# Row operations, weight splits and column steps of VectorE between attention two and the last feed-forward, in another order

## The chip, the cores and the metric

One core of one Trainium2 chip runs the whole kernel. The metric is the device time of one execution in microseconds (us). Three runs of the kernel before gave 1888.83, 1890.31 and 1890.93 us; their median is 1890.31 us. Everything is in float32, split for the matrix products as told below.

## The reference, cut to what matters

The reference computes three blocks over 512 tokens of width 1024: a differential attention layer with a feed-forward, a state-space layer with a feed-forward, and a third block with a convolution branch, a second attention and a convolutional feed-forward. The change lies in the third block, between its attention and its feed-forward:

```python
attn_l = attend_blocked(q_nope_l, q_rope_l, ...)
conv_l = conformer_conv(u_l, conv_dw_w, conv_dw_b, conv_ln_g, conv_ln_b)   # silu(layer_norm(dwconv(..)))
y_l = merge_groups(conv_l, attn_l, w_o, b_o)                # concat(conv, attn) @ w_o + b_o
x_mid = layer_norm(ALPHA * x + g1 * y_l, ln1_g, ln1_b)
f_l = conv_ffn(x_mid * (1 + sc2) + sh2, w_up, ffn_dw_w, ffn_dw_b, w_down, b_down)
x = layer_norm(ALPHA * x_mid + g2 * f_l, ln2_g, ln2_b)
```

`g1`, `sh2`, `sc2` and `g2` are rows of 1024 numbers that depend on the condition `c` (product plus bias). `conv_ffn` multiplies by `w_up`, runs a convolution over three neighbouring tokens, and multiplies by `w_down`.

## The kernel before, in words

**Products in three passes.** Each float32 operand is split into a high part of reduced precision and the rest. A product is then three TensorE matmuls (`three`, lines 444 to 446). The weights come in 272 units of 128 x 1024. SyncE loads them into a buffer `raw` of two slots (line 375); a load of unit u waits until unit u-2 has been split. ScalarE writes the high part WH (`hi`, line 1109), VectorE the rest WL (`lo`, line 1642: WL = raw - WH, two inputs in SBUF). WH and WL have four slots, so `hi` of unit u also waits until TensorE has used unit u-4.

**All queues are written out by hand.** Each engine executes its list in order; semaphores tie them. There is no planner: where a step stands in an engine's list is its priority.

**From attention two to the feed-forward.** After the last attention step VectorE sums the four convolution channels (`added`, lines 2358 to 2362), TensorE sums over partitions with a matrix of ones (L1031), VectorE subtracts the mean (L2368), ScalarE squares (L1585), TensorE sums again (L1046), ScalarE takes the root (L1588), VectorE inverts it (L2376), multiplies (L2379) and, after ScalarE's Silu (L1593), splits into XH and XL (L2383, L2385; these read ScalarE's output with a step of eight numbers, since tokens are stored by turns). Meanwhile TensorE multiplies by `w_o` in eight units, wo2+0 to wo2+7: columns 0 to 511 take units 0, 1, 3, 4 and columns 512 to 1023 units 2, 5, 6, 7; units 6 and 7 go tile by tile (128 tokens each), so that the first of the four tiles is ready first.

**The merge.** VectorE then has row operations (`merge_rows`, L2302 and L2303: row 1 = g1 + its bias, row 0 = b_o times row 1), `merge_biased` (L2307: h = ALPHA h + row 0, four tiles), and `merge(0, ...)`. There it multiplies each tile's product in PSUM by g1 into U (L2419). For columns 0 to 511 GpSimd adds U to h (L438); for columns 512 to 1023 VectorE does (L2423). `bn_stats` and `bn_aggr` (L1666, L1682) give mean and variance. ScalarE takes the root (L1462), VectorE inverts and forms a bias (L1688, L1693), and ScalarE normalizes columns 0 to 511 (L1468), then 512 to 1023 (L1470). Between the semaphores stand the `lo` of units wo2+4 to wo2+7 and of the first two units of `w_up` (up2+0, up2+1), and five small steps on 8 to 16 columns (L2441 to L2445) that fold gain, bias, scale and shift of the norm into two columns per feature tile.

**Turning into features.** TensorE transposes the normalized h (`normed_turned`, L506, sixteen for the first four feature tiles; `entry_turned`, L498, sixteen for the others). ScalarE applies scale and shift and writes to `tmp` (`scaled`, L1130). Tokens in h are stored by turns: row c of tile t, half q is token 8c + 4q + t. The convolution needs them in order, so `scaled` reads PSUM in the order stored and writes `tmp` with a step of eight numbers (`to_natural=True`). VectorE splits `tmp` into XH and XL (`split`, L1673 and L1676), one feature tile behind. `entry` then runs units up2+0 and up2+1 over the feature tiles, and the feed-forward goes on unit by unit. An earlier entry, of the state-space result into this block, has the same steps without the reordering (`scaled(t_x2, ...)`, also L1130).

Of the kernel before, what the change touches and what calls it, by code (L numbers as in the profile page):

```python
# [32 lines left out]
P = 128  # L33
# [56 lines left out]
def program(nc, io, out):  # L90
    stack = ExitStack()
    with stack:
# [170 lines left out]
        def psum(b):  # L263
            return PS[:, b, :]
# [100 lines left out]
        with nc.Block() as block:  # L365
# [75 lines left out]
            def _(pe):  # L441
# [36 lines left out]
                def chunk_by_tile(u0, k0, banks, xh, xl, kt=KD):  # L478

                    for t in range(NT):  # L480
# [9 lines left out]
                        if t < NT - 1:  # L490
                            m.then_inc(down_tile, 1)

                def entry_turned(ts, k, bank=4):

                    if k >= 4:
                        pe.wait_ge(ts.lo, ts.base + k - 3)
                    for t in range(NT):
                        m = pe.transpose(psum(bank + (ts.base + k) % 4)[:, t * P:(t + 1) * P], h[:, t, k * P:(k + 1) * P], ident[:, :])  # L498
                    m.then_inc(ts.turned, 1)

                def normed_turned(ts, layer_norm, bank):

                    for t in range(NT):
                        pe.wait_ge(norm_u, NT * layer_norm + t + 1)
                        for k in range(4):
                            m = pe.transpose(psum(bank + (ts.base + k) % 4)[:, t * P:(t + 1) * P], h[:, t, k * P:(k + 1) * P], ident[:, :])  # L506
                            if t == NT - 1:
                                m.then_inc(ts.turned, 1)

# [567 lines left out]
            def _(a):  # L1077
# [36 lines left out]
                        a.wait_ge(ts.turned, ts.turned_base + k + 1)  # L1114
                        nc.scalar.activation(XH[:, k, :], psum(bank + k % 4), ACT.Identity, scale=gain(k)).then_inc(ts.scaled, 1)

                def natural(x):

                    return x.rearrange("p (c q t) -> p t q c", t=NT, q=2)

                def scaled(ts, kt, scale, bias=0.0, n=512, to_natural=False, bank=0, banks=None, first=0):
                    for k in range(first, kt):
                        a.wait_ge(ts.turned, ts.turned_base + k + 1)
                        r = ts.base + k
                        if r >= 4:
                            a.wait_ge(ts.lo, r - 3)
                        o, i = tmp[:, r % 4, 0:n], psum(banks[k] if banks else bank + r % 4)[:, 0:n]
                        if to_natural:
                            o, i = natural(o), i.rearrange("p (t q c) -> p t q c", t=NT, q=2)
                        nc.scalar.activation(o, i, ACT.Identity, scale=scale(k),  # L1130
                                             bias=bias(k) if bias else 0.0).then_inc(ts.scaled, 1)

# [450 lines left out]
                for i in range(4):  # L1583
                    a.wait_ge(cl_dev, i + 1)
                    nc.scalar.activation(cl_t[:, i, :], Ca[:, i, :], ACT.Square).then_inc(cl_sq, 1)  # L1585
                a.wait_ge(a2_o, 4)
                a.wait_ge(cl_var, 1)
                nc.scalar.activation(rt2[:, :], psum(5), ACT.Sqrt, scale=1.0 / CC, bias=eps_ln[:, :]).then_inc(cl_rt, 1)  # L1588
# [5 lines left out]
                hi(UNITS["wo2"] + 4, 6)  # L1594
                for t in range(NT):
                    exit_tile(1, t)
                scaled(t_f2, KD, lambda k: MC[:, 1, 24 + k:25 + k], lambda k: MC[:, 1, 32 + k:33 + k], to_natural=True)
                hi(UNITS["up2"] + 2, 2)

                def up2(i, first=False):  # L1600
# [29 lines left out]
            def _(v):  # L1630
# [669 lines left out]
                def merge_rows(i, rows):  # L2300

                    step(v.tensor_tensor(rows[:, 1, :], rows[:, 1, :], rows[:, 2, :], ALU.add))  # L2302
                    step(v.tensor_tensor(rows[:, 0, :], rows[:, 0, :], rows[:, 1, :], ALU.mult))  # L2303
# [24 lines left out]
                def pair_low(p):  # L2328

                    v.wait_ge(t_cat.hi, t_cat.hi_base + p + 1)  # L2330
                    v.tensor_tensor(XL[:, p, :], OT[:, p, :], XH[:, p, :].bitcast(F32), ALU.subtract).then_inc(t_cat.lo, 1)
# [23 lines left out]
                def added(x, ready):  # L2355

                    ready(2)
                    order.after(v.tensor_tensor(csum[:, 0, :], x[0], x[1], ALU.add))
                    ready(4)
                    order.after(v.tensor_tensor(csum[:, 1, :], x[2], x[3], ALU.add))  # L2360
                    order.wait()
                    v.tensor_tensor(csum[:, 0, :], csum[:, 0, :], csum[:, 1, :], ALU.add).then_inc(cl_added, 1)

                v.wait_ge(cv_tap[0], 3 * CK)
                added([Ca[:, i, :] for i in range(4)], lambda i: v.wait_ge(cv_tap[1], CK - 1))
                v.wait_ge(cl_sum, 1)
                for i in range(4):
                    v.scalar_tensor_tensor(out=Ca[:, i, :], in0=psum(4), scalar=-1.0 / CC, in1=Ca[:, i, :], op0=ALU.mult, op1=ALU.add).then_inc(cl_dev, 1)  # L2368
# [1 line left out]
                added([cl_t[:, i, :] for i in range(4)], lambda i: v.wait_ge(cl_sq, i))  # L2370
                pair_high(3)
                pair_low(3)
                v.wait_ge(cl_rt, 1)
                rows = rb2[:, :, :].rearrange("p t q -> p (t q)")
                v.wait_ge(t_cat.turned, t_cat.turned_base + 4)
# [4 lines left out]
                for i in range(4):  # L2380
# [2 lines left out]
                    v.tensor_copy(jc(XH[:, 4 + i, :]), x).then_inc(cl_hi, 1)  # L2383
                    v.wait_ge(cl_hi, i + 1)
                    v.tensor_tensor(jc(XL[:, 4 + i, :]), x, jc(XH[:, 4 + i, :]).bitcast(F32), ALU.subtract).then_inc(cl_lo, 1)  # L2385
                lo(UNITS["wo2"] + 4)
                v.wait_ge(row1_in, 16 * 6)
                merge_rows(0, row1)
                lo(UNITS["wo2"] + 5)
                for t in range(NT):  # L2390
                    order.after(merge_biased(t))
                lo(UNITS["wo2"] + 6, 2)
                order.wait()

                def merge(i, u_last, rows):

                    if i:
                        merge_rows(i, rows)
                        step(v.scalar_tensor_tensor(out=rows[:, 0, :], in0=rows[:, 6, :], scalar=ALPHA, in1=rows[:, 0, :], op0=ALU.mult, op1=ALU.add))
                        for t in range(NT):  # L2400
                            m = v.scalar_tensor_tensor(out=h[:, t, :], in0=h[:, t, :], scalar=ALPHA, in1=rows[:, 5, :], op0=ALU.mult, op1=ALU.mult)
                        step(m)
                        for t in range(NT):
                            m = v.tensor_tensor(h[:, t, :], h[:, t, :], rows[:, 0, :], ALU.add)
                        step(m)
                    for c in range(2):
                        cs = slice(512 * c, 512 * (c + 1))
                        if c:
                            lo(UNITS["up2"] if i == 0 else UNITS["down2"] + 18, 2 + 2 * i)
                        else:  # L2410
                            if i:
                                lo(UNITS["down2"] + 11, 3)
                            v.wait_ge(unit_used, u_last[0])
                        for t in range(NT):
                            if c and t < NT - 1:
                                v.wait_ge(down_tile, 30 + 3 * i + t + 1)
                            elif c:
                                v.wait_ge(unit_used, u_last[1])
                            v.tensor_tensor(U[:, t, cs], psum(4 * (1 - c if i else c) + t), rows[:, 1, cs], ALU.mult).then_inc(m_tmp, 1)  # L2419
                            if not i and not c:  # L2420
                                continue
                            v.wait_ge(m_tmp, 8 * i + 4 * c + t + 1)
                            v.tensor_tensor(h[:, t, cs], h[:, t, cs], U[:, t, cs], ALU.add).then_inc(m_add, 1)  # L2423
                            if c and not i and t:
                                exit_tile(1, t - 1)
                            v.wait_ge(m_add, 4 * i + 4 * c * i + t + 1)
                            if c and i:
                                final_tile(t)
                            elif c:
                                aggregated(1, t)  # L2430
                                if t == NT - 1:
                                    exit_tile(1, t)
                            else:
                                stats(t, 0)
                                lo(UNITS["down2"] + 14 + t)
                        if not i and not c:
                            for t in range(NT):
                                v.wait_ge(cv_tap[1], CK - 1 + t + 1)
                                stats(t, 0)

                step(v.tensor_tensor(MC[:, 0, 24:40], MC[:, 0, 24:40], MB[:, 24:40], ALU.add))  # L2441
                step(v.tensor_scalar(MC[:, 0, 32:40], MC[:, 0, 32:40], 1.0, None, ALU.add))
                step(v.tensor_tensor(MC[:, 1, 32:40], MC[:, 1, 32:40], MC[:, 0, 32:40], ALU.mult))
                step(v.tensor_tensor(MC[:, 1, 32:40], MC[:, 1, 32:40], MC[:, 0, 24:32], ALU.add))
                step(v.tensor_tensor(MC[:, 1, 24:32], MC[:, 1, 24:32], MC[:, 0, 32:40], ALU.mult))  # L2445
                merge(0, (UNITS["wo2"] + 5, UNITS["wo2"] + 8), row1)
                split(t_f2, KD, x_hi, x_lo)
                lo(UNITS["up2"] + 2, 2)
# [120 lines left out]
```

## Time and profile before

| | |
|---|---|
| three runs | 1888.83, 1890.31, 1890.93 us |
| the profiled execution | 1887.34 us, its span 1885.6 us |
| TensorE (PE) busy | 1793.6 us, 95% of the span |
| VectorE (DVE) busy | 1297.1 us, 69% |
| ScalarE (ACT) busy | 780.9 us, 41% |
| GpSimd (POOL) busy | 47.2 us, 3% |
| mean granted TensorE clock | 0.98 of full speed |

The span is the traced stretch of that execution; 1.7 us of its time lie around it. All start times below count from the start of the span. A "pitch" is the time from one start to the next, shorter than an instruction's own duration where instructions overlap. The stretch that the change touches is 1450 to 1530 us; after it only the last feed-forward is left.

### The profile page before, as it was taken

How to read it: one execution, taken by the hardware profiler on the slowest of the kernel's cores; microseconds unless marked ns; L12 is line 12 of the kernel's file. 1: busy time of each engine (PE TensorE's matmuls, PEld its weight loads, DVE VectorE, ACT ScalarE, POOL GpSimd, SP SyncE). 2: the span in 40 equal slices, each digit the busy share in tenths (PEclk: the TensorE clock that was granted, in tenths of full speed). 3: DMA queues.
4: the chain of work that ended last, by engine and by line, in shares of the span. 5: the costliest groups of instructions: out<-in, count | busy, mean ns of one | idle time of the engine just before them, and what ended most of it. 6: DMA issues, size and time to landing. Idle time of an engine off the chain costs nothing.

```text
span 1885.6 us, 25465 instructions
## 1 busy us (share of the span) xinstructions
PE 1793.6 (95%) x9314; PEld 1439.7 (76%) x9314; DVE 1297.1 (69%) x2395; ACT 780.9 (41%) x1272; POOL 47.2 (3%) x39
## 2 busy tenths in 40 slices
PE   7998999999999991999999999999999899999998
PEld 6885578888888861888888788779755778888886
DVE  5867867866886669535654686458898967677465
ACT  5237854432343263434322332244687353333211
POOL 0000000000000000000000000000043100000000
PEclk9999999999999995999999999999999989999999
DMA  6320012354555479323444677224111222322532
GB/s 210 111 90 12 1 58 86 127 160 154 168 155 153 146 256 148 136 101 128 141 155 145 197 227 239 81 68 121 37 34 46 67 79 94 106 89 95 184 100 68
DMA packets 99927, 224.98 MB, mean 119 GB/s; under 512 B 19296, under 2 KB 48608, under 8 KB 99824
## 3 DMA queue, kind: packets, MB, share of 16 engines
q1 hardware_dynamic: 53520, 166.81, 29.1%
q10 hardware_dynamic: 46304, 56.77, 9.8%
q8 instruction: 67, 1.10, 0.2%
q14 instruction: 36, 0.29, 0.1%
HBM read 202.68 MB, written 20.87 MB: 119 GB/s over the span
## 4 chain that ended last, share of the span: by engine, by line
PE 84%; DVE 7%; ACT 3%; SPq 2%; DMA 2%; issue 1%; ACTq 1%; POOL 0%; POOLq 0%; DVEq 0%
PE PS L444 24%; PE PS L446 24%; PE PS L445 24%; SPq L408 2%; PE PS L1014 1%; DVE WL L1642 1%; PE PS L988 1%; DVE mx L1921 1%; DMA Tm<-k_scratch 1%; PE PS L653 1%; PE PS L628 1%; PE PS L1022 1%; PE PS L552 1%; PE PS L809 1%; PE PS L498 1%
## 5 line engine op out<-in xcount | busy, mean ns | idle before, releaser
L1642 DVE TENSOR_TENSOR WL<-raw,WH 128x1024 fp32r<-128x1024 f32 x228 | 279.3, 1230 | 274.0 <-ACT WH L1109 264.3
L1109 ACT CAST WH<-raw 128x1024 fp32r<-128x1024 f32 x228 | 237.5, 1047 | 489.9 <-PE PS L446 403.0
L444 PE MATMUL PS<-XH,WH 128*128 128x512 f32 x928 | 366.4, 395 | 5.0 <-DVE XL L1676 4.8
L446 PE MATMUL PS<-XH,WL 128*128 128x512 f32 x928 | 362.8, 391 | 0.0
L445 PE MATMUL PS<-XL,WH 128*128 128x512 f32 x928 | 362.6, 391 | 0.0
L444 PE MATMUL PS<-WH,AH 128*128 128x512 f32 x688 | 269.6, 392 | 0.0
L446 PE MATMUL PS<-WH,AL 128*128 128x512 f32 x688 | 267.9, 389 | 0.0
L445 PE MATMUL PS<-WL,AH 128*128 128x512 f32 x688 | 267.7, 389 | 0.0
L444 PEld LDWEIGHTS PS<-XH,WH 128*128 128x128 f32 x928 | 175.1, 189 | 43.9 <-DVE XL L1676 5.8
L444 PE MATMUL PS<-WH,XH 128*128 128x512 f32 (+2 forms) x512 | 197.1, 385 | 11.3 <-DVE XL L1712 10.3
L446 PEld LDWEIGHTS PS<-XH,WL 128*128 128x128 f32 x928 | 175.0, 189 | 36.8
L445 PEld LDWEIGHTS PS<-XL,WH 128*128 128x128 f32 x928 | 175.2, 189 | 35.4
L445 PE MATMUL PS<-WL,XH 128*128 128x512 f32 (+2 forms) x512 | 195.0, 381 | 0.0
L444 PEld LDWEIGHTS PS<-WH,AH 128*128 128x128 f32 x688 | 129.1, 188 | 28.9 <-issue 2.6
L446 PEld LDWEIGHTS PS<-WH,AL 128*128 128x128 f32 x688 | 129.1, 188 | 27.1
L445 PEld LDWEIGHTS PS<-WL,AH 128*128 128x128 f32 x688 | 129.2, 188 | 26.2
L446 PE MATMUL PS<-WH,XL 128*128 128x512 f32 (+2 forms) x384 | 145.2, 378 | 0.0
L1328 ACT ACTIVATE tmp<-PS 128x512 f32<-128x512 f32 x64 | 38.3, 598 | 197.1 <-PE PS L446 197.1
L444 PEld LDWEIGHTS PS<-WH,XH 128*128 128x128 f32 x512 | 96.5, 188 | 30.1 <-issue 10.9
L445 PEld LDWEIGHTS PS<-WL,XH 128*128 128x128 f32 x512 | 96.6, 189 | 17.5 <-issue 0.2
L1607 ACT ACTIVATE F<-PS,fb,fw 128x512 f32<-128x512 f32 x44 | 34.3, 780 | 141.2 <-PE PS L446 141.2
L2055 DVE CAST AH<-tmp 128x512 fp32r<-128x512 f32 x64 | 27.2, 425 | 83.3 <-ACT tmp L1330 82.7
(366 smaller groups left out, 2468.5 us busy)
## 6 DMA issues: line engine op xcount, KB each, us to landing
raw<-units_dram SPq DMA_DIRECT2D x272, 512.0 KB, 3.3
ada_late<-ada_units_dram ACTq DMA_DIRECT2D x48, 512.0 KB, 4.3
wi_scratch<-WIe ACTq DMA_DIRECT2D x16, 512.0 KB, 2.9
ca_scratch<-CAr ACTq DMA_DIRECT2D x32, 256.0 KB, 3.5
WI<-wi_scratch SPq DMA_DIRECT2D x16, 512.0 KB, 8.4
CA<-ca_scratch SPq DMA_DIRECT2D x16, 512.0 KB, 6.7
Tm<-k_scratch SPq DMA_DIRECT2D x8, 512.0 KB, 20.5
bc<-bc_dram ACTq DMA_DIRECT2D x16, 160.0 KB, 2.2
```

Of the source, the lines that this page charges most:

```text
L408: sp.dma_start(Tm[SG * j:SG * (j + 1)].rearrange("h (b q) n -> h b q n", q=BG), k_dram.rearrange("b (q r) n -> r b q n", q=BG)[0:SG, :, :, ...
L444: pe.matmul(o, lh, rh, start=start, stop=False)
L445: pe.matmul(o, lh, rl, start=False, stop=False)
L446: return pe.matmul(o, ll, rh, start=False, stop=stop)
L498: m = pe.transpose(psum(bank + (ts.base + k) % 4)[:, t * P:(t + 1) * P], h[:, t, k * P:(k + 1) * P], ident[:, :])
L552: m = pe.transpose(PS[:, bank0(k) + n // 4, (n % 4) * P:(n % 4 + 1) * P], WIp[:, n % 2, n // 2].rearrange("p j h -> p (j h)"), ident[:, :])
L628: m = pe.matmul(psum(2 * (n % 2) + c), QT[r, hh, t * P:(t + 1) * P], KT[r, hh, :], start=True, stop=True)
L1109: nc.scalar.copy(WH[:, (u + n) % SLOTS], raw[:, s]).then_inc(hi_done, 1)
L1328: nc.scalar.activation(tmp[:, f % 2, :], psum(4 + f if layer and first and f < 2 else f % 4), ACT.Relu).then_inc(up_relu, 1)
L1607: nc.scalar.activation(F[:, half, q, :], psum(up2_bank(f, first)), ACT.Identity, scale=fw[:, bass.ds(n, 1), 1], bias=fb[:, bass.ds(n, 1)]) ...
L1642: v.tensor_tensor(WL[:, s], raw[:, (u + n) % 2], WH[:, s].bitcast(F32), ALU.subtract).then_inc(unit_ready, 1)
L2055: v.tensor_copy(AH[:, f, :], tmp[:, 2 + f % 2, :]).then_inc(up_hi, 1)
```

## The change

1. The two row operations of `merge_rows(0, row1)` leave their place after unit wo2+4's `lo`. The addition now stands ahead of the wait for the first sum over partitions, the multiplication ahead of the wait for the root.
2. The `lo` of wo2+4 and wo2+5 stand together, that of wo2+6 after two of the four `merge_biased`, that of wo2+7 after all four.
3. The five column steps leave their place ahead of `merge(0)`. They and the `lo` of up2+0 and up2+1 stand between the four `bn_stats` of columns 0 to 511, each of which waits for GpSimd.
4. ScalarE gets a square root of one number after the four squares, ahead of its waits for the second sum.
5. The reordering of the tokens leaves `scaled`. The transposes of this entry write PSUM with a step of eight numbers instead, and `scaled` reads and writes without a step.

```diff
+                def turned_columns(ts, k, t, bank):
+                    if ts is t_f2:
+                        return psum(bank + (ts.base + k) % 4).rearrange("p (c q t) -> p t q c", t=NT, q=2)[:, t]
+                    return psum(bank + (ts.base + k) % 4)[:, t * P:(t + 1) * P]
...
-                        m = pe.transpose(psum(bank + (ts.base + k) % 4)[:, t * P:(t + 1) * P], h[:, t, k * P:(k + 1) * P], ident[:, :])
+                        m = pe.transpose(turned_columns(ts, k, t, bank), h[:, t, k * P:(k + 1) * P], ident[:, :])
...
-                        if to_natural:
-                            o, i = natural(o), i.rearrange("p (t q c) -> p t q c", t=NT, q=2)
...
+                nc.scalar.activation(qs2[:, 1, 0:1], qs2[:, 0, 0:1], ACT.Sqrt)
                 a.wait_ge(a2_o, 4)
                 a.wait_ge(cl_var, 1)
...
                 added([Ca[:, i, :] for i in range(4)], lambda i: v.wait_ge(cv_tap[1], CK - 1))
+                v.wait_ge(row1_in, 16 * 6)
+                order.after(v.tensor_tensor(row1[:, 1, :], row1[:, 1, :], row1[:, 2, :], ALU.add))
                 v.wait_ge(cl_sum, 1)
...
                 pair_low(3)
+                order.after(v.tensor_tensor(row1[:, 0, :], row1[:, 0, :], row1[:, 1, :], ALU.mult))
                 v.wait_ge(cl_rt, 1)
...
-                lo(UNITS["wo2"] + 4)
-                v.wait_ge(row1_in, 16 * 6)
-                merge_rows(0, row1)
-                lo(UNITS["wo2"] + 5)
+                lo(UNITS["wo2"] + 4, 2)
+                order.wait()
                 for t in range(NT):
                     order.after(merge_biased(t))
-                lo(UNITS["wo2"] + 6, 2)
+                    if t % 2:
+                        lo(UNITS["wo2"] + 6 + t // 2)
                 order.wait()
...
                         if c:
-                            lo(UNITS["up2"] if i == 0 else UNITS["down2"] + 18, 2 + 2 * i)
+                            if i:
+                                lo(UNITS["down2"] + 18, 4)
...
                             for t in range(NT):
                                 v.wait_ge(cv_tap[1], CK - 1 + t + 1)
                                 stats(t, 0)
-
-                step(v.tensor_tensor(MC[:, 0, 24:40], MC[:, 0, 24:40], MB[:, 24:40], ALU.add))
-                ... (four more column steps)
+                                if t % 3 == 0:
+                                    lo(UNITS["up2"] + t // 3)
+                                ffn_columns(t)
```

`ffn_columns(1)` holds the first two of the five column steps, `ffn_columns(2)` the other three.

## Rows read from the trace of the kernel before

**Rows 1.** Groups of PE, 1530 to 1885: busy and mean, then idle before.
```profile
L444 PE MATMUL PS<-XH,WH 128*128 128x512 f32 x334 | 129.9, 389 | 0.0
```

**Rows 2.** PE in order of time: start, duration, bracket for idle before and releaser.
```profile
1500.66 0.39 PE L446 MATMUL PS<-WH,XL 128*128 128x512 f32 x1
...
1508.79 1.12 PE L506 MATMUL PS<-ident,h 128*128 128x128 f32 x4 [1.08 <-ACT h L1468]
1512.72 0.80 PE L444 MATMUL PS<-XH,WH 128*128 128x512 f32 x1 [2.81 <-DVE XL L1676]
```

**Rows 3.** DVE in order of time, 1460 to 1507.
```profile
1462.34 3.35 DVE L2376 RECIPROCAL rb<-rt 128x512 f32<-128x512 f32 x1 [2.22 <-ACT rt L1588]
...
1476.26 1.22 DVE L2302 TENSOR_TENSOR row<-row 128x1024 f32<-128x1024 f32 x1
...
1479.92 4.62 DVE L2307 SCALAR_TENSOR_TENSOR h<-h,row 128x1024 f32<-128x1024 f32 x4
1484.46 2.35 DVE L1642 TENSOR_TENSOR WL<-raw,WH 128x1024 fp32r<-128x1024 f32 x2
1486.73 0.17 DVE L2441 TENSOR_TENSOR MC<-MC,MB 128x16 f32<-128x16 f32 x1
...
1487.74 2.48 DVE L2419 TENSOR_TENSOR U<-PS,row 128x512 f32<-128x512 f32 x4
...
1493.59 0.69 DVE L1666 BATCH_NORM_STATS2 bst<-h 128x6 f32<-128x512 f32 x1 [0.55 <-POOL h L438]
1494.20 2.34 DVE L1642 TENSOR_TENSOR WL<-raw,WH 128x1024 fp32r<-128x1024 f32 x2
1496.46 0.68 DVE L2419 TENSOR_TENSOR U<-PS,row 128x512 f32<-128x512 f32 x1
...
1504.01 0.69 DVE L2419 TENSOR_TENSOR U<-PS,row 128x512 f32<-128x512 f32 x1
```

**Rows 4.** ACT in order of time: table load, and `hi` of wo2+6 and up2+1.
```profile
1460.32 1.28 ACT L1588 ACT_TABLE_LOAD   x1 [3.92 <-PE PS L1046]
...
1479.71 1.05 ACT L1109 CAST WH<-raw 128x1024 fp32r<-128x1024 f32 x1 [5.20 <-DMA raw<-units_dram]
...
1492.31 1.05 ACT L1109 CAST WH<-raw 128x1024 fp32r<-128x1024 f32 x1 [2.07 <-DMA raw<-units_dram]
```

**Rows 5.** POOL in order of time: its adds in attention two and in the merge.
```profile
1426.12 2.32 POOL L435 TENSOR_TENSOR Ca<-Ca,tmp 128x512 f32<-128x512 f32 x1 [3.18 <-ACT tmp L1577]
1428.61 1.50 POOL L435 TENSOR_TENSOR Ca<-Ca,tmp 128x512 f32<-128x512 f32 x1 [0.17 <-POOL Ca L435]
...
1440.58 1.62 POOL L435 TENSOR_TENSOR Ca<-Ca,tmp 128x512 f32<-128x512 f32 x1 [2.97 <-ACT tmp L1577]
...
1488.51 5.04 POOL L438 TENSOR_TENSOR h<-h,U 128x512 f32<-128x512 f32 x4 [40.71 <-DVE U L2419]
```

**Rows 6.** DVE in order of time, beside those adds of attention two.
```profile
1427.23 1.76 DVE L2331 TENSOR_TENSOR XL<-OT,XH 128x512 fp32r<-128x512 f32 x1
...
1440.99 2.29 DVE L1642 TENSOR_TENSOR WL<-raw,WH 128x1024 fp32r<-128x1024 f32 x1
```

**Rows 7.** ACT's L1130 in order of time, in the earlier and the last entry.
```profile
1229.24 2.79 ACT L1130 ACTIVATE tmp<-PS,MC 128x512 f32<-128x512 f32 x4 [0.61 <-PE PS L506]
...
1509.31 4.39 ACT L1130 ACTIVATE tmp<-PS,MC 128x512 f32<-128x512 f32 x4 [0.57 <-PE PS L506]
```

**Rows 8.** PE in order of time, in the earlier entry.
```profile
1228.68 1.11 PE L506 MATMUL PS<-ident,h 128*128 128x128 f32 x4 [1.54 <-ACT h L1468]
1231.80 0.79 PE L444 MATMUL PS<-XH,WH 128*128 128x512 f32 x1 [2.01 <-DVE XL L1676]
```

**Rows 9.** The chain of waits: start, length, what; one feature tile's four transposes.
```profile
1520.81 0.44 PE PS L498 x4
```

**Rows 10.** Windows: bounds, length, busy PE, PEld, DVE, ACT, POOL, clock, DMA.
```profile
1231.80:1235.40 3.60, 3.60 (x11) 2.91 (x12) 1.82 (x4) 0.23 (x1) 0.00 (x0) 0.50 0.00 0
...
1518.70:1522.00 3.30, 3.30 (x19) 2.71 (x18) 1.22 (x3) 2.09 (x2) 0.00 (x0) 0.99 0.00 0
```

More of the change, by code:

```diff
@@ L505, in normed_turned @@
                         for k in range(4):
-                            m = pe.transpose(psum(bank + (ts.base + k) % 4)[:, t * P:(t + 1) * P], h[:, t, k * P:(k + 1) * P], ident[:, :])
+                            m = pe.transpose(turned_columns(ts, k, t, bank), h[:, t, k * P:(k + 1) * P], ident[:, :])
                             if t == NT - 1:
@@ L1115, in entry_hi, with scaled @@
                         nc.scalar.activation(XH[:, k, :], psum(bank + k % 4), ACT.Identity, scale=gain(k)).then_inc(ts.scaled, 1)
-                def natural(x):
-                    return x.rearrange("p (c q t) -> p t q c", t=NT, q=2)
-                def scaled(ts, kt, scale, bias=0.0, n=512, to_natural=False, bank=0, banks=None, first=0):
+                def scaled(ts, kt, scale, bias=0.0, n=512, bank=0, banks=None, first=0):
                     for k in range(first, kt):
@@ L1596, in _ @@
                     exit_tile(1, t)
-                scaled(t_f2, KD, lambda k: MC[:, 1, 24 + k:25 + k], lambda k: MC[:, 1, 32 + k:33 + k], to_natural=True)
+                scaled(t_f2, KD, lambda k: MC[:, 1, 24 + k:25 + k], lambda k: MC[:, 1, 32 + k:33 + k])
                 hi(UNITS["up2"] + 2, 2)
@@ L2385, in _, with ffn_columns @@
                     v.tensor_tensor(jc(XL[:, 4 + i, :]), x, jc(XH[:, 4 + i, :]).bitcast(F32), ALU.subtract).then_inc(cl_lo, 1)
-                lo(UNITS["wo2"] + 4)
-                v.wait_ge(row1_in, 16 * 6)
-                merge_rows(0, row1)
-                lo(UNITS["wo2"] + 5)
+                lo(UNITS["wo2"] + 4, 2)
+                order.wait()
                 for t in range(NT):
                     order.after(merge_biased(t))
-                lo(UNITS["wo2"] + 6, 2)
+                    if t % 2:
+                        lo(UNITS["wo2"] + 6 + t // 2)
                 order.wait()
+                def ffn_columns(n):
+                    if n == 1:
+                        step(v.tensor_tensor(MC[:, 0, 24:40], MC[:, 0, 24:40], MB[:, 24:40], ALU.add))
+                        step(v.tensor_scalar(MC[:, 0, 32:40], MC[:, 0, 32:40], 1.0, None, ALU.add))
+                    if n == 2:
+                        step(v.tensor_tensor(MC[:, 1, 32:40], MC[:, 1, 32:40], MC[:, 0, 32:40], ALU.mult))
+                        step(v.tensor_tensor(MC[:, 1, 32:40], MC[:, 1, 32:40], MC[:, 0, 24:32], ALU.add))
+                        step(v.tensor_tensor(MC[:, 1, 24:32], MC[:, 1, 24:32], MC[:, 0, 32:40], ALU.mult))
                 def merge(i, u_last, rows):
@@ L2439, in merge @@
                                 stats(t, 0)
-                step(v.tensor_tensor(MC[:, 0, 24:40], MC[:, 0, 24:40], MB[:, 24:40], ALU.add))
[L2442 to L2445, printed above, removed]
+                                if t % 3 == 0:
+                                    lo(UNITS["up2"] + t // 3)
+                                ffn_columns(t)
                 merge(0, (UNITS["wo2"] + 5, UNITS["wo2"] + 8), row1)
```

## Prediction

> **What bounds the kernel now.** I read the busy table of the page first, then the groups of TensorE by stretch, then the engines in order of time over the changed stretch, then the chain of waits and the granted clock. After 1530 us TensorE waits for nothing: the group shown and the five beside it have 0.0 us of idle time before them [rows 1]. So whatever moves the last feed-forward's start moves the end by the same amount. Ahead of it stands one hole: the last matmul of `w_o` starts at 1500.66, the first of `w_up` at 1512.72 [rows 2]. Up to 1500.66, from 1456 on, TensorE runs without a wait; what counts is the hole.
>
> The hole hangs on VectorE. TensorE's last tile is done at about 1501.05, but VectorE multiplies it at 1504.01, since it began the first tile's product only at 1496.46, with 2.41, 2.57 and 2.57 us (sum 7.55) from tile to tile [rows 3]; that tile was ready at about 1492.9 (12 matmuls a tile, 2.73 us, back from 1501.05). It was late because of what stands in front of it: rows and biases to 1484.5, two `lo`, five column steps, four products from 1487.74, four `bn_stats` paced by GpSimd, two `lo` from 1494.20 [rows 3]. From VectorE's product at 1504.01 to TensorE's matmul at 1512.72 it is 8.71 us of ping-pong between VectorE, ScalarE and TensorE, the last part of it ScalarE's strided writes: four in 4.39 us here against four in 2.79 in the earlier entry [rows 7].
>
> **The change, part by part.**
>
> *Row operations and the early root.* The addition (1.14 us of pitch) goes into VectorE's wait for TensorE's first sum (1.28 us long, from 1451.97), the multiplication (1.24 us) into its wait for the root, 2.22 us before 1462.34 [rows 3]. The table load of 1.28 us [rows 4] now lies in ScalarE's wait of 3.92 us before it, so the root comes at 1461.0. VectorE's multiplication ends at about 1461.3, so the reciprocal starts 1.0 us earlier; multiplications, splits and the `lo` of wo2+4 follow. TensorE doesn't profit: wo2+3 starts at 1473.6 and its two channels are split by 1471.8 already. Cost at nothing, cover gone: the addition would delay the mean by at most 1.1 us, which has 1.9 us of slack at wo2+3.
>
> *Order of the `lo`.* wo2+4 and wo2+5 end at 1475.35 and 1476.5. Loads: `lo` of wo2+4 ended at 1476.35 before and ScalarE had wo2+6 at 1479.71, 3.35 us later; of a pair split at 1485.6 and 1486.8 the second landed by 1492.31, 6.7 us after the first could start [rows 4]. So wo2+6 lands at 1478.7, wo2+7 at 1481.9. VectorE: two biases to 1478.8 (4.54 us for four [rows 3]), 0.95 us of waiting, `lo` to 1480.9, two biases to 1483.2, `lo` of wo2+7 to 1484.35 (TensorE needs it at 1490.0). TensorE frees columns 0 to 511 at 1484.5, so the four products start at 1484.7 instead of 1487.74: 3.0 us earlier, and from here TensorE sets the start, not VectorE.
>
> *Between the `bn_stats`.* Products end at 1487.1; GpSimd adds from 1485.45 at 1.26 us each (5.04 for four, with VectorE's products beside it unslowed [rows 5]). Here a new wait appears. In attention two a `lo` of 1.13 us took 2.29 when GpSimd was in an add begun at 1440.58, exactly to the add's end at 1442.2 plus 1.1 [rows 5, 6]; and GpSimd's add at 1426.12 took 2.32 behind a `lo`. They exclude each other, and they took turns: GpSimd first, then the waiting VectorE split of 0.6 us (1.76), then GpSimd's next add (1.50 instead of 1.26). So: `bn_stats` 0 to 1487.75; `lo` of up2+0 waits for add 1 (1487.97), ends 1489.05; add 2 runs 1489.05 to 1490.3; `bn_stats` 1 to 1489.75; columns 1; `bn_stats` 2 to 1491.4; columns 2 behind add 3 (1490.4 to 1491.65), ending 1492.25; `bn_stats` 3 (0.69 [rows 3]) to 1492.95; `lo` of up2+1 to 1494.05 (ScalarE has its high part at 1491.15, after TensorE frees the slot at 1490.0). The first product of columns 512 to 1023 then starts at 1494.05 instead of 1496.46, and the last 7.55 us later, at 1501.6: **2.4 us earlier**. Queued behind these waits are only VectorE's own steps and GpSimd's adds 2 and 3, for which only `bn_stats` wait.
>
> No row shows the small column steps beside GpSimd. If they don't wait, the chain is 0.6 us shorter, the first product starts at 1493.45, and TensorE's own end at 1501.05 becomes the bound: 2.9 us. If they wait, 2.4. I take 2.4, since all long VectorE operations with two SBUF inputs waited. The Trainium skill ("SBUF — State Buffer", section "Who interferes with whom") says that a VectorE instruction with two inputs in SBUF and a GpSimd instruction that reads SBUF exclude each other for the whole instruction, whatever the size. By that rule the gain here is 2.4; without it 2.9. The products that read PSUM beside GpSimd agree with it (2.48 us for four).
>
> *Without the step in ScalarE.* In the earlier entry, with the same steps, from the last transposes to the first matmul it is 3.12 us (1228.68 to 1231.80 [rows 8]), here 3.93 (1508.79 to 1512.72 [rows 2]). **0.8 us.** For the other feature tiles ScalarE is hidden: TensorE has four of them in hand.
>
> *With the step in the transposes.* Four transposes take 0.44 us [rows 9], 0.11 each. On the path lie the four of the last token tile and the sixteen in `entry`, 20 in all. No row shows TensorE writing with a step. Lower bound: nothing. Upper: ScalarE's same step cost 4.39 / 2.79 = 1.57 on its pitch; taken as 1.9 to be safe, 20 x 0.10 = 2.0 us. I take 0.5, nearer to nothing, because the nearest row is TensorE's own 0.11, of which only the streaming part could stretch.
>
> The Trainium skill ("SBUF — State Buffer", section "Door 1: The DMA port swizzle") says that a PSUM access which is not contiguous slows matmuls significantly. By that rule the term would lie at the upper bound or beyond, and the whole gain would shrink to 1.2 us or less; no row here shows it.
>
> **Sum:** 2.4 + 0.8 - 0.5 = 2.7 us. Against the profiled execution, 1887.34 (span 1885.6 and 1.7 around it), that is 1884.6. That execution lies 3.0 us below the median of the three runs, 1890.31; against the median the forecast is **1887.6 us**.
>
> The clock makes part of that scatter. It fell to half at 1505.1, in the hole, and the new hole, 1501 to about 1509.8, is still longer than the one of the earlier entry (1224.3 to 1231.80), where it fell too. At half speed the entry ran from 1512.72 to 1518.7, 6.0 us, against 3.6 us in the earlier entry [rows 10]; half of each is lost, 3.0 and 1.8. So 1.2 us either way come from when it rises.
>
> **Rivals.**
> 1. *GpSimd keeps the turn.* If its four back-to-back adds (no semaphore between them, unlike attention two) hold VectorE off to 1490.45, `lo` of up2+0 ends at 1491.6, the rest needs 2.8 + 1.0 + 1.15 us less overlaps: first product at 1495.7. Gain 0.8 + 0.8 - 0.5 = 1.1: 1889.2. Against it: the turns taken at 1427 to 1430.
> 2. *TensorE's end becomes the bound and the step is free.* 2.9 + 0.8 = 3.7: 1886.6. For it: nothing contradicts; against it: two assumptions at once.
> 3. *The clock holds or rises sooner.* The hole is 3.2 us shorter and starts with two groups of transposes back to back. If it doesn't fall, the 3.0 us of half speed go too: 2.7 + 3.0 = 5.7, 1884.6. Against it: it fell in the earlier, shorter hole.
> 4. *Slower.* The stepped writes are several times as slow. Place: the 20 transposes. From 3.2 / 20 = 0.16 us more apiece (0.27 instead of 0.11) they eat the whole gain; at four times as slow (0.44) they cost 6.6, net 3.4 slower: 1893.7. Only beyond 0.35 more apiece is it slower by over 0.2%. For it speaks that the same step slowed ScalarE [rows 7]; against it, that all of the 16 transposes in `entry` would have to be slow. The section of the Trainium skill on the port swizzle, named above, speaks for it too.
> 5. *It does nothing:* wo2+7's load lands 2 us later than worked out; then the products start at 1486.7 and the gain is about that of rival 1, with which it is counted.
>
> **How the numbers follow.** Forecast 0.5 (its own range 1886.2 to 1889.2, the upper end with the stepped write at its upper bound), rival 1 with 5 0.14, rival 2 0.17, rival 3 0.12, rival 4 0.07. 0.2%, what a measurement of this kernel can tell from no change, is 3.8 us: 1886.5. Faster by more: rival 3 (0.12), some two thirds of rival 2, which lies at the border (0.12), and the forecast's tail (0.07): 0.31. Slower by more: 0.04 of rival 4 and scatter, 0.05. Same: 0.64. The range reaches from near rival 3, 1884.8, to 1890.9, rival 1 and scatter and a stepped write up to 0.15 us.
>
> **What would show it.** Right: the first L2419 of columns 512 to 1023 near 1494.05 and the last near 1501.6; a `lo` stretched to about 1.3 us and a GpSimd add of about 2.3 us beside it; four L1130 in about 2.8 us; a reciprocal near 1461.3; the four transposes of a feature tile at 0.44 to 0.6 us. Wrong: transposes of over 0.9 us for four; GpSimd's four adds in 5.0 us with a `lo` of 3.7; TensorE waiting before 1500; no half clock after 1505.

## The result and the profile after

The changed kernel took 1884.0 us (median of 14 runs, 1881.82 to 1889.42) against 1889.51 us before (14 runs, 1886.06 to 1893.16). The ratio is 0.9973, 95% interval 0.9963 to 0.9983: 5.1 us, or 3.2 to 7.0, faster. A second timing of the same kernel, among the experiments below, gave 0.9986, 0.9977 to 0.9994: 2.6 us, or 1.1 to 4.3. The profiled execution took 1886.88 us, its span 1885.1, only 0.5 us less than the profiled one before.

So the two spans say next to nothing, and the first thing to find is a piece of the trace that does. It is the hole between `w_o` and `w_up`, TensorE in order of time, the changed kernel:

```profile
1503.39 0.40 PE L446 MATMUL PS<-WH,XL 128*128 128x512 f32 x1
1503.63 0.60 PE L512 MATMUL PS<-ident,h 128*128 128x128 f32 x4
1504.94 0.66 PE L512 MATMUL PS<-ident,h 128*128 128x128 f32 x4 [0.71 <-ACT h L1468]
1507.51 1.07 PE L512 MATMUL PS<-ident,h 128*128 128x128 f32 x4 [1.91 <-ACT h L1468]
1509.71 1.11 PE L512 MATMUL PS<-ident,h 128*128 128x128 f32 x4 [1.12 <-ACT h L1468]
1512.78 0.79 PE L444 MATMUL PS<-XH,WH 128*128 128x512 f32 x1 [1.96 <-DVE XL L1677]
```

The last matmul of `w_o` starts at 1503.39, 2.7 us **later** than before, and the first of `w_up` at 1512.78, where it was at 1512.72 [rows 2]. The hole is 9.39 us instead of 12.06: **2.67 us** shorter. VectorE in the same stretch:

```profile
1454.58 1.22 DVE L2368 TENSOR_TENSOR row<-row 128x1024 f32<-128x1024 f32 x1
...
1462.73 1.22 DVE L2376 TENSOR_TENSOR row<-row 128x1024 f32<-128x1024 f32 x1
1463.87 3.35 DVE L2380 RECIPROCAL rb<-rt 128x512 f32<-128x512 f32 x1
...
1487.57 2.48 DVE L2433 TENSOR_TENSOR U<-PS,row 128x512 f32<-128x512 f32 x4 [0.46 <-PE PS L446]
1489.97 0.69 DVE L1667 BATCH_NORM_STATS2 bst<-h 128x6 f32<-128x512 f32 x1
1490.57 1.40 DVE L1643 TENSOR_TENSOR WL<-raw,WH 128x1024 fp32r<-128x1024 f32 x1
1491.89 0.68 DVE L1667 BATCH_NORM_STATS2 bst<-h 128x6 f32<-128x512 f32 x1
1492.50 0.66 DVE L2401 TENSOR_TENSOR MC<-MC,MB 128x16 f32<-128x16 f32 x1
1493.19 1.22 DVE L2402 TENSOR_SCALAR MC<-MC 128x8 f32<-128x8 f32 x1
1494.44 0.69 DVE L1667 BATCH_NORM_STATS2 bst<-h 128x6 f32<-128x512 f32 x1
...
1496.25 1.21 DVE L1643 TENSOR_TENSOR WL<-raw,WH 128x1024 fp32r<-128x1024 f32 x1
1497.37 0.68 DVE L2433 TENSOR_TENSOR U<-PS,row 128x512 f32<-128x512 f32 x1
...
1504.92 0.69 DVE L2433 TENSOR_TENSOR U<-PS,row 128x512 f32<-128x512 f32 x1
```

These lines answer to [rows 3]. All times must be read against the last `w_o` matmul (1503.39 here, 1500.66 before). The four products start 15.8 us ahead of it, before 12.9: 2.9 us earlier, and they wait for TensorE. From there to the first product of columns 512 to 1023 it is 9.80 us, before 8.72: 1.1 us are given back. That product is 1.82 us earlier, and so is the last one. GpSimd's and ScalarE's lines beside them, the changed kernel, which answer to [rows 5, 7]:

```profile
1488.34 6.04 POOL L438 TENSOR_TENSOR h<-h,U 128x512 f32<-128x512 f32 x4 [37.85 <-DVE U L2433]
```
```profile
1510.22 2.79 ACT L1130 ACTIVATE tmp<-PS,MC 128x512 f32<-128x512 f32 x4 [0.57 <-PE PS L512]
```

The adds take 6.04 us instead of 5.04, as one of them waited for the `lo`: e8 below takes the `lo` away, and the 5.04 are back. ScalarE's four take 2.79 instead of 4.39. The chain of waits has the transposes of one feature tile at

```profile
1520.41 0.44 PE PS L504 x4
```

which is the 0.44 us of [rows 9]; in the hole, at half clock, the last four take 1.11 us here and 1.12 before [rows 2]. Writing PSUM with a step of eight numbers costs TensorE nothing that these lines show.

**Where the 2.7 us ahead of the hole come from.** The two profiled executions part company long before the change, in the state-space stage. The chain of waits, first before, then after:

```profile
728.65 19.79 DMA Tm<-k_scratch
748.48 9.96 PE PS L796 x128
```
```profile
730.77 20.70 DMA Tm<-k_scratch
751.51 9.71 PE PS L802 x128
```

TensorE waits there for eight loads of about 20 us; after them it is 3.0 us later in the second execution, in code that the change does not touch (L796 and L802 are the same line). Of these 3.0 us, 2.1 are there already when the load shown begins, so its 0.9 us more are the smaller part. From 760 us to the end of `w_o` the distance stays at 2.7 to 2.8 us. In the twelve profiles of this study the matmuls behind that wait start between 746.3 and 752.2 us, and the last `w_o` matmul between 1498.75 and 1503.39. So most of the scatter of several us within each set of runs is there by 752 us (in e5 and e7 about 2 us more come behind it); what sets it is not shown. No single execution can be compared with another by its span.

### The profile page after: what moved, and what is told of

The parts are those of the page before. It is cut to its first block, busy times and chain, and to the rows that moved or that the text cites. A ratio compares the mean times of both kernels' runs of the same rounds, so it can differ in the third digit from the quotient of the medians.

```text
span 1885.1 us, 25467 instructions
## 1 busy us (share of the span) xinstructions
PE 1794.5 (95%) x9314; PEld 1440.9 (76%) x9314; DVE 1299.0 (69%) x2395; ACT 777.2 (41%) x1273; POOL 48.2 (3%) x39
## 4 chain that ended last, share of the span: by engine, by line
PE 88%; DVE 6%; ACT 2%; SPq 2%; issue 1%; DMA 1%; ACTq 0%; DVEq 0%
PE PS L444 26%; PE PS L446 25%; PE PS L445 25%; SPq L408 2%; PE PS L1020 1%; PE PS L994 1%; DMA Tm<-k_scratch 1%; DVE mx L1922 1%; PE PS L659 1%; PE PS L634 1%; PE PS L815 1%; PE PS L1028 1%; PE PS L558 1%; DVE WL L1643 1%; PE PS L504 1%
```

## The experiments

Three lengths of each profile are compared: the **hole** (start of the last `w_o` matmul to start of the first of `w_up`), the **entry** (from there to the start of the third feature tile of `w_up`), and within it the time at half clock. They are differences of starts, good to about 0.01 us. From the third feature tile to the last matmul it is 347.93 us in every one of the twelve profiles, to 0.01 us.

| kernel | hole | entry | at half clock | ratio to before, 95% |
|---|---|---|---|---|
| before | 12.06 | 15.72 | 6.0 | |
| changed | 9.39 | 15.20 | 5.1 | 0.9973 (0.9963 to 0.9983) |
| e1_step_only | 11.21 | 14.89 | 4.3 | 0.9996 (0.9987 to 1.0005) |
| e2_order_only | 10.25 | 14.84 | 4.1 | 0.9988 (0.9979 to 0.9997) |
| e3_before_warm | 12.17 | 12.97 | 0 | 0.9988 (0.9978 to 0.9998) |
| e4_after_warm | 9.26 | 12.90 | 0 | 0.9974 (0.9964 to 0.9984) |
| e5_after_again | 9.39 | 14.28 | 3.0 | 0.9986 (0.9977 to 0.9994) |
| e6_cols_early | 8.37 | 15.67 | 6.0 | 0.9987 (0.9979 to 0.9996) |
| e7_cols_early_warm | 8.23 | 12.90 | 0 | 0.9965 (0.9953 to 0.9978), 5 runs |
| e8_lo_back | 9.77 | 15.00 | 4.6 | one execution, 1885.60 us |
| e9_no_early_root | 10.03 | 15.08 | 4.8 | one execution, 1886.12 us |
| e10_rows_only | 9.22 | 15.39 | 5.3 | 0.9986 (0.9975 to 0.9997) |

The hole repeats: 9.39 us in both profiles of the changed kernel. The entry is 12.9 us and about half of its time at half clock. Except for the changed kernel, which has two (e5 is the second), each row rests on one profile. From its fall to its rise the half clock lasted 13.6 us before, 6.8 in e5's profile and 10.2 in each of the other seven without fillers, with holes from 8.37 to 11.21 us: the length of the hole doesn't set it here.

### e1_step_only

```diff
 (the kernel before)
+    m = pe.transpose(turned_columns(ts, k, t, bank), h[:, t, k * P:(k + 1) * P], ident[:, :])
-    scaled(t_f2, KD, ..., to_natural=True)
+    scaled(t_f2, KD, ...)
```

> The kernel before with part 5 alone: the transposes write PSUM with the step, ScalarE reads and writes without. Theory A (only the work on the path counts; the rest of the measured gain is in the turns that the clock takes): four L1130 in 2.8 us instead of 4.39, four transposes still 0.44 us, 0.8 us faster, ratio 0.9996. Theory B (the shorter hole makes TensorE's clock come back sooner, beyond the work saved): 0.8 us and up to 1 us of clock more, ratio 0.9991.

TensorE in order of time, e1:

```profile
1502.25 0.39 PE L446 MATMUL PS<-WH,XL 128*128 128x512 f32 x1
...
1513.46 0.79 PE L444 MATMUL PS<-XH,WH 128*128 128x512 f32 x1 [1.96 <-DVE XL L1682]
```

Hole 11.21, 0.85 us less. The ratio, 0.9996, has no change and both theories within its interval. The term of the step is 0.85 us.

### e2_order_only

```diff
 (the changed kernel)
-    m = pe.transpose(turned_columns(ts, k, t, bank), ...)
+    m = pe.transpose(psum(bank + (ts.base + k) % 4)[:, t * P:(t + 1) * P], ...)
+    scaled(t_f2, KD, ..., to_natural=True)
```

> The changed kernel with part 5 undone: ScalarE writes with the step again, the order of VectorE stays changed. Theory A: first product of columns 512 to 1023 as early as in the changed kernel (1.8 us earlier than before, counted from the end of w_o), 1.8 us faster than before, ratio 0.9990. Theory B: 1.8 us and up to 1.5 us of clock, ratio 0.9983.

TensorE in order of time, e2:

```profile
1498.75 0.39 PE L446 MATMUL PS<-WH,XL 128*128 128x512 f32 x1
...
1509.01 0.79 PE L444 MATMUL PS<-XH,WH 128*128 128x512 f32 x1 [2.81 <-DVE XL L1683]
```

Hole 10.25, 1.81 us less than before. 0.85 and 1.81 add up to the 2.66 of the whole. The ratio, 0.9988, can't tell the two theories apart.

### e3_before_warm and e4_after_warm

```diff
     for t in range(NT):
         ...                        # the transposes of token tile t
+        if ts is t_f2:
+            pe.wait_ge(unit_ready, UNITS["up2"] + 1)
+            for _ in range(COUNT[t]):
+                pe.matmul(psum(4), WH[:, UNITS["up2"] % SLOTS, 0:P], WH[:, UNITS["up2"] % SLOTS, 0:512], start=True, stop=True)
```

`COUNT` is (7, 7, 6, 12) in the kernel before and (2, 7, 6, 9) in the changed one.

> The kernel before with 32 useless matmuls (128x512, 0.23 us each) in the hole between w_o and w_up: 7, 7, 6 and 12 behind the transposes of the four token tiles, into a PSUM bank that w_up starts anew. They leave the result as it is and keep TensorE's clock at full. Theory A and B: the half-speed stretch after 1505 goes, and the first twelve matmuls of w_up take 0.23 instead of 0.43 us: 2 to 3 us faster than before, ratio 0.9987.

> The changed kernel with useless matmuls in the same hole (2, 7, 6 and 9). No half-speed stretch there. Theory A: the clock costs the changed kernel as much as the kernel before, so this one is 2 to 3 us faster than the changed kernel and 2.6 us faster than the kernel before with its fillers: ratio to before 0.9973. Theory B: the changed kernel has already gained part of the clock, so the fillers give it less (under 1 us), and the distance to the kernel before with fillers is still 2.6 us: ratio again near 0.9973, but equal to that of the changed kernel without fillers.

The windows of the stretch after the first `w_up` matmul (bounds, length, busy PE, PEld, DVE, ACT, POOL, granted clock, DMA share, GB/s), first the changed kernel, then with fillers:

```profile
1512.78:1517.80 5.02, 5.02 (x14) 4.04 (x15) 2.22 (x6) 1.00 (x2) 0.00 (x0) 0.50 0.01 3
1517.90:1521.00 3.10, 3.10 (x19) 2.59 (x19) 1.56 (x3) 0.89 (x2) 0.00 (x0) 1.00 0.00 0
```
```profile
1512.50:1517.00 4.50, 4.46 (x23) 3.71 (x24) 2.89 (x6) 1.54 (x3) 0.00 (x0) 1.00 0.00 0
```

Fourteen instructions of TensorE in 5.02 us at half clock (1.2 of 2.4 GHz), 23 in 4.50 at full. With the fillers, hole and entry together are 2.64 us shorter in the kernel before and 2.43 us shorter in the changed one, so by these profiles the clock costs both kernels about as much, as theory A has it; against the changed kernel's second profile, which came to full clock sooner, it is 1.5 us. The two kernels with fillers, timed side by side, compare the versions without the clock: 25.14 against 22.16 us in hole and entry, 3.0 less, and 3.3 us less by the means of their runs (1.4 either way). The entry of 12.90 us against 12.97 also shows that its stepped transposes cost nothing. The timings of the changed kernel with and without fillers (e4 0.9974, the first timing 0.9973) seemed to favour theory B; the next experiment puts that 0.9973 in doubt.

### e5_after_again

No edit: the changed kernel once more.

> The changed kernel, timed once more. In the traces so far the stretch from the last w_o matmul to the third feature tile of w_up is 27.8 us before and 24.6 us after (3.2 less), the stretch behind it is equal to 0.01 us, and all other differences arise before 830 us, where nothing was changed. Theory C (the 5.1 us measured are 3 us of the change and 2 us of chance in that early stretch): 2.6 to 3.2 us faster than before, ratio 0.9985. Theory D (the change saves something besides that no profile so far shows): again 4.5 to 5 us, ratio 0.9975.

Ratio 0.9986 against 23 runs of before. That is theory C's figure, and theory D's 0.9975 lies just outside its interval; but the two intervals for this one kernel overlap, so the first was not shown to be wrong. Both timings together, 26 runs (mean 1884.96 us) against the 86 runs of before in four series (mean 1888.74), give 3.8 us, with 1.0 either way. The hole explains 2.7 of them. Hole and entry together are 3.2 us shorter than before in the first profile and 4.1 in this one: the entry, by the clock, gave 0.5 and 1.4 us. So the rest may be the clock: at half speed the changed kernel's two profiles spent 5.1 and 3.0 us, the nine profiles without fillers 3.0 to 6.0, without relation to the hole's length. One profile of the kernel before, the one with the longest half speed, can't settle it.

### e6_cols_early

```diff
 (the changed kernel)
     for t in range(NT):
         order.after(merge_biased(t))
         if t % 2:
+            if t == 1:
+                ffn_columns(1)
+                ffn_columns(2)
             lo(UNITS["wo2"] + 6 + t // 2)
...
-                                ffn_columns(t)
```

> The changed kernel with the five column steps in VectorE's wait for the high part of wo2+6 (1.1 us long) instead of between the bn_stats. If GpSimd's adds held up the column steps (0.66 us for one of 16 columns, 1.22 us for one of 8 that take 0.17 us alone): first product of columns 512 to 1023 earlier by 1.07 us, at 1496.3 on the changed kernel's time scale, so that TensorE's own end nearly binds; stretch from w_o to the third feature tile 23.5 us; 1.0 us faster than the changed kernel. The rival, that the bn_stats wait for the adds anyway and the column steps only filled that wait: no gain.

VectorE in order of time:

```profile
1481.10 0.17 DVE L2393 TENSOR_TENSOR MC<-MC,MB 128x16 f32<-128x16 f32 x1
1481.29 0.17 DVE L2394 TENSOR_SCALAR MC<-MC 128x8 f32<-128x8 f32 x1
...
1495.99 0.69 DVE L2436 TENSOR_TENSOR U<-PS,row 128x512 f32<-128x512 f32 x1
...
1503.74 0.69 DVE L2436 TENSOR_TENSOR U<-PS,row 128x512 f32<-128x512 f32 x1 [0.20 <-PE PS L446]
```

Without GpSimd beside them the two steps take 0.17 us; between the `bn_stats` they took 0.66 and 1.22. Hole 8.37, 1.02 less than the changed kernel. The last product now waits 0.20 us for TensorE, so no further change of VectorE's order ahead of it can shorten the hole. The clock rose late in this execution (6.0 us at half speed) and the entry gave 0.5 us back. The timing doesn't confirm the gain: the ratio, 0.9987, is not better than e5's 0.9986, with which it was timed.

### e7_cols_early_warm

```diff
 (e6_cols_early)
+    ...   # the fillers of e4_after_warm with COUNT = (0, 7, 6, 9)
```

> The same with useless matmuls in the hole (0, 7, 6 and 9), which keep the clock at full. Expected: 1.07 us from the column steps and 2.5 us from the clock, stretch 21.1 us, the end 3.5 us ahead of the changed kernel and 6.1 to 6.7 us ahead of the kernel before: ratio 0.9967. If the clock costs the changed kernel less than its profile shows, ratio 0.9978.

Hole 8.23, entry 12.90: 21.13 us from `w_o` to the third feature tile, against 24.59 in the changed kernel and 27.78 before. Its timing rests on five runs: 1882.06 us, ratio 0.9965, the lowest of the study, though its interval overlaps that of e4.

### e8_lo_back

```diff
 (the changed kernel)
                         if c:
-                            if i:
-                                lo(UNITS["down2"] + 18, 4)
+                            lo(UNITS["up2"] if i == 0 else UNITS["down2"] + 18, 2 + 2 * i)
...
-                                if t % 3 == 0:
-                                    lo(UNITS["up2"] + t // 3)
```

> The changed kernel with the two lo of up2+0 and up2+1 back behind the four bn_stats, the column steps still between them. If VectorE's lo and GpSimd's adds exclude each other, taking up2+0 out from between gives GpSimd its 1.1 us back (four adds in 5.0 us instead of 6.04), and what VectorE gained by overlap it loses by waiting: first product within 0.4 us of the changed kernel's, later by 0.3. If they don't, it is 1.1 us later.

GpSimd's line, e8:

```profile
1486.91 5.04 POOL L438 TENSOR_TENSOR h<-h,U 128x512 f32<-128x512 f32 x4 [37.85 <-DVE U L2432]
```

The adds are back at 5.04 us, the hole is 9.77, 0.38 more than in the changed kernel. Of the 1.13 us of the `lo` that was put beside the adds, two thirds came back as waiting.

### e9_no_early_root

```diff
 (the changed kernel)
-                nc.scalar.activation(qs2[:, 1, 0:1], qs2[:, 0, 0:1], ACT.Sqrt)
```

> The changed kernel without the early square root (part 4 undone). If the start of the four products hangs on VectorE's chain from the reciprocal on: reciprocal 1.2 us later, every lo behind it too, four products 0.65 us later against the end of w_o, hole from w_o to w_up 10.0 us instead of 9.39. If TensorE's own end of columns 0 to 511 sets the start with slack, as the prediction had it: hole still 9.4 us.

VectorE in order of time, e9:

```profile
1463.72 3.35 DVE L2379 RECIPROCAL rb<-rt 128x512 f32<-128x512 f32 x1 [1.08 <-ACT rt L1588]
...
1486.90 2.48 DVE L2432 TENSOR_TENSOR U<-PS,row 128x512 f32<-128x512 f32 x4
```

The reciprocal waits again, and the four products start without waiting for TensorE: VectorE's chain sets them. Hole 10.03. The early root is worth 0.64 us of the hole.

### e10_rows_only

```diff
 (the kernel before)
+                v.wait_ge(row1_in, 16 * 6)
+                order.after(v.tensor_tensor(row1[:, 1, :], row1[:, 1, :], row1[:, 2, :], ALU.add))
                 v.wait_ge(cl_sum, 1)
...
+                order.after(v.tensor_tensor(row1[:, 0, :], row1[:, 0, :], row1[:, 1, :], ALU.mult))
                 v.wait_ge(cl_rt, 1)
...
                 lo(UNITS["wo2"] + 4)
-                v.wait_ge(row1_in, 16 * 6)
-                merge_rows(0, row1)
+                order.wait()
                 lo(UNITS["wo2"] + 5)
 (and the early square root on ScalarE)
```

> The kernel before with only the two row operations moved and the early square root (parts 1 and 4); the lo, the column steps and the step stay as they were. If VectorE's work beside GpSimd's adds brings nothing, since the two exclude each other: products start as early as in the changed kernel (bound by TensorE), 8.7 us from there to the first product of columns 512 to 1023, as before, against 9.8 in the changed kernel; hole 9.1 us (12.06 before, 10.25 in the changed kernel without the step), 2.9 us faster than before, ratio 0.9985. If the new places of the lo and column steps carry the gain: hole 11 us or more, ratio 0.9995.

TensorE, then VectorE in order of time, e10:

```profile
1501.34 0.40 PE L446 MATMUL PS<-WH,XL 128*128 128x512 f32 x1
...
1510.56 0.80 PE L444 MATMUL PS<-XH,WH 128*128 128x512 f32 x1 [2.81 <-DVE XL L1677]
```
```profile
1485.52 2.48 DVE L2422 TENSOR_TENSOR U<-PS,row 128x512 f32<-128x512 f32 x4 [0.59 <-PE PS L446]
...
1494.25 0.68 DVE L2422 TENSOR_TENSOR U<-PS,row 128x512 f32<-128x512 f32 x1
```

Hole 9.22, with 8.73 us from the products to the first product of the second half. The two row operations and the root alone take 2.84 us out of the hole. The other new places of VectorE's steps (parts 2 and 3) put 1.03 back (10.25 in e2), and the step takes 0.86 out again: 9.39. e8 and e10 part the two. From the four products to the first of the second half it is 8.73 us in e10, 10.18 in e8 with the column steps between the `bn_stats`, and 9.80 in the changed kernel with the `lo` there too. So the column steps cost 1.45 us there and the `lo` gave 0.38 back; part 2, which moved the other `lo`, brought nothing that can be seen.

## Why the prediction was right or wrong

The measured 1884.0 us lies 0.8 us below the range's low end, and 3.6 below the forecast. The sign, and the place of the gain, were right. **The step that failed is the one from the gain in the trace to a time:** the base of 1890.31 us, from three runs, and the range around it, which took the clock's 1.2 us either way for the scatter. Over 14 runs the base was 1889.51, which makes 0.8 of the 3.6 us. The other 2.8 are the difference of the medians, 5.5 us (the ratio makes it 5.1), against the 2.7 added up. The hole gave those 2.7; the entry, put at nothing, gave 0.5 and 1.4 in two profiles; and all runs together give 3.8. What is left of the 5.5 is scatter as far as the second timing shows, and its cause stays open.

- **The bound.** TensorE after 1530 us without a wait, and everything shifts one to one: right, 347.93 us in every profile.
- **The four products** 3.0 us earlier, started by TensorE: measured 2.9, with a wait of 0.46 for TensorE.
- **The early root.** The reciprocal was to start 1.0 us earlier, and did by 1.2, counted from the end of `w_o`. That TensorE doesn't profit was wrong. (The addition's pitch in the trace of before is 1.26 us, not the 1.14 of the working; nothing hangs on it.) The working looked at `wo2+3` on TensorE and found slack. The same chain runs on through the `lo` and the biases to the products, and there it has little: 0.64 us (e9). The loads it worked out were right or early (wo2+6 came as forecast, wo2+7 0.8 us sooner), so rival 5 fell. The sum did not suffer, since its times for the `lo` already carried the earlier root; the statement on what the edit is worth did.
- **Between the `bn_stats`: 2.4 us taken, 1.8 measured.** That the column step with two inputs waits for GpSimd was right (0.66 us). What failed is the price of the next one, a `tensor_scalar` of 128x8 with one input, which the sum had at 0.2 us: it took 1.22, the whole of GpSimd's fourth add. Of that 1.0 us some 0.3 came back, since the other three column steps, forecast to wait for the last add, no longer had to, and closer steps gave back about as much. From the four products to the first of the second half it is 9.80 us instead of the 9.35 worked out; with the 0.1 at the products that makes the 0.6. The turns were taken as forecast: the `lo` behind the second add, the first column step behind the third (the prediction counts the adds from 0). Rival 1 fell. Of rival 2 the free step came true, but TensorE's own end became the bound only in e6. What the working didn't ask was whether these steps had a better place, and e6 and e10 show two.
- **ScalarE without the step:** 0.8 us taken, 0.85 measured (e1, which holds the stepped transposes too).
- **The transposes with the step:** 0.5 us taken, 0.44 us for four as before, so nothing. Rival 4 fell. The Trainium skill ("SBUF — State Buffer", section "Door 1: The DMA port swizzle") says that PSUM accesses that are not contiguous slow matmuls significantly; for these writes the measurement decides against it.
- **The sum,** 2.7 us, met the measured 2.67 us of the hole by luck, because two errors cancelled: 0.6 us too much up to the first product of the second half, and 0.5 taken off for transposes that cost nothing.
- **The clock** fell in the shorter hole too, so rival 3, that it holds, fell in its strict form. In its looser form, that the clock rises sooner, it came true in part: 5.1 and 3.0 us at half speed instead of 6.0. The estimate of 3.0 and 1.8 us for what the clock costs brackets the 2.4 to 2.6 us that the fillers gave back, but not the 1.5 against e5's profile.
- **The range failed** since it had 1.2 us either way for the clock and next to nothing for the rest of the scatter. Runs of one kernel spread over 7 us, in the profiles mostly from ahead of 752 us and from the clock's turns. The medians of the kernel before ran from 1888.17 to 1889.51 us in four series, those of the changed kernel were 1884.0 and 1886.39. Three runs within 2.1 us of each other had looked like a steady kernel; the profiled execution, 3.0 us below their median, was the sign that they weren't. Whether another 1 us of true gain lies in the clock stays open.

The Trainium skill ("SBUF — State Buffer", section "Who interferes with whom") names `tensor_scalar` among the instructions that can take the port pair shared with GpSimd, if its operands meet certain conditions. The trace agrees: 1.22 us beside the add, 0.17 without (e6).

## What to carry to other kernels

Move a step into a wait only after asking what that wait is for: behind another engine's semaphore it was free (rows and root, 2.84 us), beside GpSimd's adds, which held it up, it was paid in full (column steps, 1.02 us of the hole). When a step gets earlier, follow its chain to the last instruction that anyone waits for, not to the first consumer with slack. And where runs scatter by more than the effect, measure the length between two events of one trace: here the hole was 9.39 us in both profiles of the changed kernel, where its two medians lay 2.4 us apart.

## What the runs showed of the hardware

- A VectorE `tensor_scalar` of 128x8 float32 in SBUF waited for a GpSimd `tensor_tensor` to end (1.22 us instead of 0.17), although it has one tensor input; `bn_stats` (0.69 us) and products with one operand in PSUM (2.48 us for four) took as long as without it.
- GpSimd's four back-to-back adds let a waiting VectorE `lo` in between the second and the third, and took 6.04 us instead of 5.04.
- TensorE's transposes into PSUM with a step of 32 bytes run as fast as contiguous ones, 0.11 us each, while ScalarE's writes to SBUF with the same step took 1.05 us of pitch instead of 0.67.
- 24 and 32 useless matmuls in a hole of 9 and 12 us kept the granted clock at full (e4, e3) and gave back 2.4 (1.5 against the kernel's second profile) and 2.6 us.
